# Gate buffers reloaded in four transfers each, and a reordered VectorE turn, in a Hawk/GLA/PEER decoder layer

## The diff under test

Each of the three loads becomes four transfers of two blocks, with a semaphore each. The load of `zsb` is issued in pieces between ScalarE's roundings. VectorE's wait for the store of `h_out` moves from turn 4 to ahead of turn 0. The low parts move from turns 4 to 7 (two each) to turns 5, 6 and 7 (two each) and behind turn 7 (two).

```diff
-    sig_stored, zsa_in, sr_in, zsb_in = (sem(n) for n in ("sig_stored", "zsa_in", "sr_in", "zsb_in"))
+    sig_stored = sem("sig_stored")
+    zsa_in, sr_in, zsb_in = ([sem(f"{n}{i}") for i in range(KT // 2)] for n in ("zsa_in", "sr_in", "zsb_in"))
@@ ScalarE
-            def from_dram(dst, first, done):
-                act.dma_start(dst[:, :, :], s_dram[first:first + KT, :, :].rearrange("k p t -> p k t")
-                              ).then_inc(done, 16)
+            def from_dram(dst, first, done, i):
+                act.dma_start(dst[:, 2 * i:2 * i + 2, :],
+                              s_dram[first + 2 * i:first + 2 * i + 2, :, :].rearrange("k p t -> p k t")
+                              ).then_inc(done[i], 16)
 
             act.wait_ge(tile_done, N_PA)
-            from_dram(zsa, 0, zsa_in)
+            for i in range(KT // 2):
+                from_dram(zsa, 0, zsa_in, i)
...
             act.wait_ge(small_out, 16)
-            from_dram(sr, KT, sr_in)
+            for i in range(KT // 2):
+                from_dram(sr, KT, sr_in, i)
             act.wait_ge(states_done, 1)
             act.dma_start(h_out, hfin[:, :, :]).then_inc(small_out, 16)
...
             for k in range(KT):
                 act.wait_ge(ya_done, KT + k + 1)
                 A(y2_hi[:, k, :], o[:, k, META:], ACT.Copy).then_inc(yhi_done, 1)
+                if k % 2:
+                    from_dram(zsb, 2 * KT, zsb_in, k // 2)
             act.wait_ge(small_out, 32)
-            act.wait_ge(ya_done, 2 * KT)
-            from_dram(zsb, 2 * KT, zsb_in)
@@ VectorE
-            dve.wait_ge(zsa_in, 16)
+            def low_ob(k):
+
+                dve.wait_ge(yhi_done, KT + k + 1)
+                V.tensor_tensor(y2_lo[:, k, :], o[:, k, META:], f(y2_hi[:, k, :]), ALU.subtract
+                                ).then_inc(ylo_done, 1)
+
+            dve.wait_ge(small_out, 32)
             for m in range(KT):
                 n = N_PA + m
+                dve.wait_ge(zsa_in[m // 2], 16)
                 dve.wait_ge(tile_done, n + 1)
                 V.tensor_tensor(halves(mix[:, m, :]), opair(n % 2), halves(zsa[:, m, :]), ALU.mult
                                 ).then_inc(pair_free[n % 2], 1)
...
                     dve.wait_ge(o_norm, 1 + 2 * (h + 1))
-                    dve.wait_ge(sr_in, 16)
+                    dve.wait_ge(sr_in[h], 16)
                     for k in (2 * h, 2 * h + 1):
                         V.tensor_tensor(o[:, k, META:], o[:, k, META:], sr[:, k, :], ALU.mult).then_inc(ya_done, 1)
-                if m == HEADS:
-                    dve.wait_ge(small_out, 32)
-                if m >= HEADS:
-                    for k in (2 * (m - HEADS), 2 * (m - HEADS) + 1):
-                        dve.wait_ge(yhi_done, KT + k + 1)
-                        V.tensor_tensor(y2_lo[:, k, :], o[:, k, META:], f(y2_hi[:, k, :]), ALU.subtract
-                                        ).then_inc(ylo_done, 1)
-
-            dve.wait_ge(zsb_in, 16)
+                else:
+                    for k in (2 * (m - HEADS) - 2, 2 * (m - HEADS) - 1):
+                        low_ob(k)
+            for k in range(2 * (KT - HEADS) - 2, KT):
+                low_ob(k)
+
             for m in range(KT):
                 n = N_PB + m
+                dve.wait_ge(zsb_in[m // 2], 16)
```

## What the kernel has to compute

```python
ya = jax.nn.gelu(ga, approximate=False) * ha           # RG-LRU branch
o = rmsnorm(o, gla_norm_g).reshape(B, T, GLA_HEADS * GLA_DV)
yb = o * jax.nn.silu(r)                                # GLA branch
m = jax.nn.sigmoid(za) * (ya @ w_pa) + jax.nn.sigmoid(zb) * (yb @ w_pb)
x = x + m @ w_out
```

## Where the time went without the edit

| what | before |
|---|---|
| median time of 3 executions | 2262.32 us (2260.19 to 2263.39) |
| the profiled execution: its own time, its span | 2258.74 us, 2256.9 us |
| TensorE busy | 2207.0 us, 98% of the span |
| VectorE busy | 1483.2 us, 66% |
| ScalarE busy | 652.2 us, 29% |
| GpSimd busy | 1233.4 us, 55% |
| chain that ended last, by engine | PE 91%, DVE 6%, DMA 1%, ACT 1% |
| TensorE idle, waiting for `mix` (line 1505) | 5.6 us in 2 waits, longest 3.1 us |

### One profiled run, no edit

The page is one execution under the profiler, slowest core; times in us unless marked ns, Lnnn a source line. Parts: engine busy times, 40 slices in busy tenths (PEclk is TensorE's granted clock), DMA queues, the critical chain, the costliest instruction groups (busy, mean ns, idle before and its releaser), DMA issues.

```text
span 2256.9 us, 39556 instructions
## 1 busy us (share of the span) xinstructions
PE 2207.0 (98%) x14900; PEld 2146.9 (95%) x14900; DVE 1483.2 (66%) x3518; ACT 652.2 (29%) x818; POOL 1233.4 (55%) x929
## 2 busy tenths in 40 slices
PE   7999999999999999999999999999999999999997
PEld 7999989999999999999999999999999999999996
DVE  6432743687765486878788878321378777777776
ACT  3212322673110011223222232322333333333322
POOL 4544333354555455677777777771136565656551
PEclk9999999999999999999999999999999999999998
DMA  6445354657998757764444443444698889898963
GB/s 207 135 145 154 120 159 148 200 165 262 319 328 277 224 162 216 214 202 132 132 131 132 129 128 128 129 128 148 246 337 314 328 316 336 295 347 301 341 231 119
DMA packets 294963, 477.71 MB, mean 212 GB/s; under 512 B 33008, under 2 KB 206192, under 8 KB 292560
## 3 DMA queue, kind: packets, MB, share of 16 engines
q1 hardware_dynamic: 203008, 285.84, 40.0%
q10 hardware_dynamic: 54992, 123.20, 14.7%
q0 software_dynamic: 36864, 67.45, 8.9%
HBM read 394.75 MB, written 148.75 MB: 241 GB/s over the span
## 4 chain that ended last, share of the span: by engine, by line
PE 91%; DVE 6%; DMA 1%; ACT 1%; issue 1%; ACTq 0%; DVEq 0%; POOL 0%; POOLq 0%
PE ps L527 59%; PE ps L789 27%; PE ps L633 1%; PE ps L745 1%; DMA sr<-sig_scratch 1%; PE ps L687 1%; PE ps L709 1%; DVE h_lo L1210 1%; DVE rstd L1512 0%; PE ps L699 0%; PE ps L566 0%; PE ps L660 0%; DVE attn L1317 0%; DVE o L1520 0%; DVE zed L1306 0%
## 5 line engine op out<-in xcount | busy, mean ns | idle before, releaser
L1599 DVE TENSOR_TENSOR w_lo<-w_raw,w_hi 128x1024 fp32r<-128x1024 f32 x242 | 296.6, 1226 | 394.7 <-ACT w_hi L1077 392.9
L472 POOL DMA_INDIRECT gate_table<-g_sum,g_idx x384 | 416.2, 1084 | 149.4 <-issue 126.6
L1077 ACT ACTIVATE w_hi<-w_raw 128x1024 fp32r<-128x1024 f32 x242 | 256.6, 1060 | 816.5 <-PE ps L527 522.5
L527 PE MATMUL ps<-n_hi,w_hi 128*128 128x288 f32 x2048 | 439.0, 295 | 0.3 <-POOL w_lo L454 0.3
L527 PE MATMUL ps<-n_lo,w_hi 128*128 128x288 f32 x2048 | 435.7, 294 | 0.0
L527 PE MATMUL ps<-n_hi,w_lo 128*128 128x288 f32 x2048 | 434.9, 293 | 0.0
L451 POOL TENSOR_SCALAR w_hi<-w_raw 128x1024 fp32r<-128x1024 f32 x110 | 130.1, 1183 | 462.1 <-issue 346.0
L789 PE MATMUL ps<-c_hi,w_hi 128*128 128x448 f32 x1024 | 371.9, 363 | 1.0 <-issue 0.8
L789 PE MATMUL ps<-c_hi,w_lo 128*128 128x448 f32 x1024 | 371.2, 362 | 0.0
L789 PE MATMUL ps<-c_lo,w_hi 128*128 128x448 f32 x1024 | 368.8, 360 | 0.0
L527 PEld LDWEIGHTS ps<-n_lo,w_hi 128*128 128x128 f32 x2048 | 329.6, 187 | 0.0
(11 more groups left out here) (289 smaller groups left out, 3183.8 us busy)
## 6 DMA issues: line engine op xcount, KB each, us to landing
value_rows<-in_down SPq DMA_DIRECT2D x128, 512.0 KB, 5.5
w_raw<-in_up SPq DMA_DIRECT2D x128, 512.0 KB
w_raw<-in_down SPq DMA_DIRECT2D x128, 512.0 KB
w_raw<-in_trunk SPq DMA_DIRECT2D x96, 512.0 KB
act_scratch<-ast ACTq DMA_DIRECT2D x128, 288.0 KB, 2.2
gate_table<-zeros SPq DMA_DIRECT2D x32, 896.0 KB, 8.1
c_act<-act_scratch ACTq DMA_DIRECT2D x16, 1792.0 KB, 17.4
c_gate<-gate_table ACTq DMA_DIRECT2D x16, 1792.0 KB, 22.7
```

Source lines behind the costliest of these rows:

```text
L472: nc.gpsimd.indirect_dma_start(g_cells, bass.IndirectOffsetOnAxis(ap=idx, axis=0), gate, None).then_inc(scattered, 16)
L527: last = nc.tensor.matmul(ps[:, 2 * p + a, 0:w], wt[:, k, :], act[:, k, t0 + a * w:t0 + (a + 1) * w], start=k == 0 and part == 0, stop=k = ...
L1077: A(w_hi[j % 2][:, :, :], w_raw[j][:, :, :], ACT.Copy).then_inc(d_hi_done, 1)
L1599: V.tensor_tensor(w_lo[j % 2][:, :, :], w_raw[j][:, :, :], f(w_hi[j % 2][:, :, :]), ALU.subtract).then_inc(d_lo_done, 1)
```

## A guess before measuring

TensorE was taken to set the end nearly everywhere. 2262.3 us plus 5.4 net loss (8.5 - 3.1) plus 2 for the clock made 2269.7; the forecast was 2269.5 us, range 2264.5 to 2273.5.

## Timing with the edit

The kernel needs nearly the same time, 0.43% more.

The change made the kernel slower: 2271.53 us median of 6 executions (2270.44 to 2272.66) against 2262.52 us (2260.19 to 2263.56) for the kernel before. The measured ratio is 1.0043 (the two medians alone make 1.0040), with a 95% interval from 1.0033 to 1.0053, that is 7.5 to 12.0 us.

What follows compares the result with a forecast made beforehand.

Steps and rivals of the forecast that it cites:

- the store, not the load, would release the first product: Stage of w_pa, ahead of turn 0: the h_out store lands at 541.4 us, so VectorE's first product waits however early zsa arrives.
- the first product would move by 8.5 us: VectorE's first product with zsa goes from 532.87 to 541.4 us, and TensorE's third tile from 533.68 to about 542.2.
- the bytes queued ahead of it stay the same: Queue ahead of the h_out store: bytes unchanged, so it still lands at 541.4 us, 18.9 us after its issue.
- 2 us for the clock: TensorE's third tile of w_pa: if the long wait halves the clock, it starts slowly, estimated at 2 us.
- the second wait of 3.07 us would go: TensorE's wait until 574.56 us in w_pa ends because VectorE's product of turn 5 comes about when wanted; 3.07 us saved.
- the gone wait for `sr` (1.63 us): VectorE behind its first product: no more waiting for sr, 1.63 us saved ahead of its product of turn 5.
- the low parts (2.26 us): VectorE before turn 5: two low parts, 2.26 us, now stand behind that turn's product, which comes sooner.
- the small store overtakes the loads: Opposite case: h_out's store overtakes or lands before 525 us, both waits go, about 2256.7 us; faster by over 0.2%: 0.06.
- the prize, 5.6 us in two waits: TensorE in the stage of w_pa: waits of 2.53 and 3.07 us for PSUM pairs, all the change could win.

## Afterwards

### Why the prediction was right, and where it was off

The main cause of the 9.0 us (2262.52 to 2271.53) is one moved line, VectorE's wait for the small store of final states: it held TensorE's third tile of the stage for 14.60 us in place of 2.53. With that wait put back and the rest of the change kept, the kernel took 2255.66 us, 0.23% under the 2260.31 us of the kernel before beside it (interval 0.13 to 0.32%); with the wait alone moved in the kernel before, it took 2268.93 us, 0.38% over (interval 0.23 to 0.52%). The prediction said slower, by this mechanism, at 2269.5 us.

- **That the store, not the load, would release the first product: right.** The product waited 23.47 us for the store. The prediction argued that the bytes ahead of it in the queue stay the same; that the queue is the reason was shown by issuing the store first: it landed in 4.3 us in place of 14.2, and the kernel took 2257.40 us with the wait still ahead of turn 0. The Trainium skill's page "DMA: Bandwidth & Descriptors", section "Queues, rings and completion order", says that each DMA engine takes a queue's descriptors in order and that a completion is counted only behind every earlier write of that engine; these runs agree, with 4.3 against 14.2 us.
- **That the first product would move by 8.5 us: the term that was mis-sized.** It moved by 12.07, and TensorE's wait for its third tile grew as much, from 2.53 to 14.60 us. The step that failed was the one from "the bytes queued ahead of it stay the same" to an unchanged landing: the bytes were the same, but as eight transfers they took longer than as two. The store landed 22.95 us after the first issue of `zsa` against 19.95 before, and that issue itself came 0.5 us later in the stage. With whole loads and only the wait moved it was 19.7 us, and TensorE waited 11.03 us, 8.5 more than before, as the prediction put it.
- **2 us for the clock: right.** The granted clock fell to 0.50 during the wait, and the third tile took 8.18 us against 6.34 for the fourth, 1.84 us. With only the wait moved it was 2.56 us, behind a shorter wait.
- **That the second wait of 3.07 us would go: right, but only a part of the reason held.** It was put down to the gone wait for `sr` (1.63 us) and to the low parts (2.26 us) moved behind the product of turn 5. The low parts were not needed: the wait also went where they stayed ahead of that product, with the wait for the store alone moved and with the quarters alone. What the prediction left out is GpSimd. From the first product to the end of the first head VectorE took 12.2 us before (532.87 to 545.02) and 8.1 in the changed kernel (546.74 to 554.87): the wait for `sr` was gone, and the multiplication by `sr` took 1.43 us in place of 3.86, since no GpSimd instruction lay over it now.
- **The new order of the low parts** won nothing beside the quarters (2255.66 us with it, 2255.49 without), and it added a wait of 0.8 us at the first tile of `w_pb`, which the prediction did not have. It helped only with the store issued first, where VectorE's turns stayed slow: TensorE waited 0.90 us there, and some 3 us would have stood without the new order, an estimate from the 2.26 us of the low parts; no run shows it.
- **The other side, "the small store overtakes the loads":** it did not; it landed at 546.7 us of the span, 0.7 us behind the last of the loads issued ahead of it.

That 2269.5 came so near 2271.53 is in part luck. The prediction's terms make 7.4 us and those of the traces 11.6, while the medians differ by 9.0: the profiled execution of the kernel before, from which the terms are read, was 3.8 us under its median.

The prediction's view of the prize, 5.6 us in two waits, holds: with the wait put back the stage of `w_pa` and what follows to a common point in the expert stage is 4.8 us shorter than before, and with the quarters alone 5.5 us.

### What to carry to other kernels

In this kernel a wait for a 36 KB store was a wait for the 4.6 MB of loads issued ahead of it on the same queue (14.2 us to landing, 4.3 when issued first). Before moving such a wait forward, look up in the trace when the transfer landed, not how large it is. Where a buffer is reused, put the wait at the first instruction that writes the overlap, or issue the small store ahead of the large loads. A loss on TensorE's path can cost more than the wait itself: the first tile behind waits of 14.60 and 11.03 us ran in part at the lower clock and took 1.84 and 2.56 us longer.

### What the runs showed of the hardware that was not expected

- Two loads of 2,304 KB took longer in quarters than whole: the store behind them landed 21.9 to 22.95 us after the first issue in three kernels with quarters (wait put back, quarters alone, the change) and 19.7 to 19.95 us in two with whole loads. Where the store went first, the last quarter of `sr` still landed some 22 us after the first issue of `zsa`; whole, `sr` was in after 19.3 to 19.6. Why is left open.
- The first quarter of `zsa`, 576 KB, took 4.7 us to land with the wait put back and 7.7 us in the changed kernel, so a quarter of the bytes was not a quarter of the 11.4 us.
- How long an issue held ScalarE did not go by the size of the transfer: the small store's issue took 6.74 to 7.01 us behind two whole loads and 0.48 us behind eight quarters in the changed kernel, where the last three quarters' issues had taken 4.62 us.
